# Ten raw weight buffers over the tokens' memory, one weight ring for two stages

## The diff under test

After the last values are projected, the own tokens' high and low parts are copied out of the tokens' memory: the high part by ScalarE to the memory of `lora`, the low part by VectorE to that of `key_direction`. From the third of the 24 late rows on, the rows go to ten raw buffers that stand over the tokens' memory. ScalarE issues rows 2 to 4 once the copies are done, SyncE rows 5 to 7, the memory tokens, the maps' stores and reads, rows 8 to 11, and after the last scatter rows 18 to 23; ScalarE issues rows 12 to 17 in the slots. The first ten rows of the last stage follow in the same ring. One object `Weights` holds the items of both stages, with the same high and low buffers; the last stage adds three raw buffers as before.

```diff
@@ -195,15 +195,19 @@
-    def __init__(self, nc, sem, items, raw_slots, slots):
-        self.nc, self.items, self.R, self.N = nc, items, raw_slots, slots
-        self.w_in = [sem(f"item_in{j}") for j in range(raw_slots)]
+    def __init__(self, nc, sem, items, raw_of, slots):
+        self.nc, self.items, self.raw_of, self.N = nc, items, raw_of, slots
+        self.w_in = [sem(f"item_in{j}") for j in range(max(raw_of) + 1)]
...
-    def take_raw(self, ctx):
-        raw = ctx.enter_context(self.nc.sbuf_tensor("raw_" + str(len(self.items)), [P, self.R, D], F32))
-        self.raw = [raw[:, j, :] for j in range(self.R)]
+    def take_raw(self, ctx, slots):
+        raw = ctx.enter_context(self.nc.sbuf_tensor("raw_" + str(len(self.items)), [P, slots, D], F32))
+        self.raw = [raw[:, j, :] for j in range(slots)]
+    def before(self, n):
+        return [j for j in range(n) if self.raw_of[j] == self.raw_of[n]]
@@ -222,22 +226,22 @@
...
-        if n >= self.R:
-            sp.wait_ge(self.lo_out, n - self.R + 1)
-        sp.dma_start(self.view(self.raw, n % self.R, shape), src).then_inc(self.w_in[n % self.R], 16)
+        if self.before(n):
+            sp.wait_ge(self.lo_out, self.before(n)[-1] + 1)
+        sp.dma_start(self.view(self.raw, self.raw_of[n], shape), src).then_inc(self.w_in[self.raw_of[n]], 16)
...
-        act.wait_ge(self.w_in[n % self.R], 16 * (n // self.R) + 16)
+        act.wait_ge(self.w_in[self.raw_of[n]], 16 * len(self.before(n)) + 16)
...
-        self.nc.scalar.copy(self.parts(n)[0], self.view(self.raw, n % self.R, shape)).then_inc(self.hi_out, 1)
+        self.nc.scalar.copy(self.parts(n)[0], self.view(self.raw, self.raw_of[n], shape)).then_inc(self.hi_out, 1)
...
-        self.nc.vector.tensor_tensor(low, self.view(self.raw, n % self.R, shape), high,
+        self.nc.vector.tensor_tensor(low, self.view(self.raw, self.raw_of[n], shape), high,
@@ -671,42 +675,19 @@
...
-        w_in = tile_rows(d["w_in"][0])
-        items, at = [], {}
-        def item(key, c0):
-            at[key] = len(items)
-            items.append((w_in[:, :, c0:c0 + P], (KT, P), None))
-        def item_of(kind, i):
-            item((kind, i), RW0 + "RKV".index(kind) * D + i * P)
-        for kind, i in (("K", 0), ("R", 0), ("R", 1), ("R", 2), ("R", 3), ("V", 0), ("R", 4), ("R", 5), ("R", 6),
-                        ("R", 7)):
-            item_of(kind, i)
-        for i in range(1, PAIRS):
-            item_of("K", i)
-            item_of("V", i)
-        LATE = [(name, k) for name in ("gate_a", "gate_b", "da") for k in range(KT)]
-        for name, k in LATE:
-            src, c0 = (tile_rows(d["w_da_proj"][0]), 0) if name == "da" else (w_in, GATE0 + D * (name == "gate_b"))
-            at[name, k] = len(items)
-            items.append((src[:, k:k + 1, c0:c0 + D], (1, D), None))
+        split, at, LATE = weights.split, weights.at, weights.LATE
...
-        split = Split(nc, sem, items, 2, 3)
-        split.take_raw(ctx)
-        split.take_parts(ctx)
+        FIRST, PRIMED, BY_ACT = weights.FIRST, weights.FIRST + weights.WINDOW, 6
+        AHEAD = FIRST + 3
...
-        key_at = nc.sbuf_base
...
+        dirn_at = nc.sbuf_base
@@ -745,11 +726,14 @@
-        mem = nc.alloc_sbuf_tensor_at("mem_in_window", [P, MT_, D], F32, offset=key_at)
+        mem = weights.keys
+        own_x = tuple(nc.alloc_sbuf_tensor_at("own_x_" + part, [P, KT, OWN], F32R, offset=offset)
+                      for part, offset in (("high", m.lora_at), ("low", dirn_at)))
         attn_parts = [nc.alloc_sbuf_tensor_at("attn_" + part, [P, KT, OWN], F32R, offset=rate_at + 4 * S * j)
...
         stats, moments, mem_rstd = sb("mem_stats", [P, 2, 6]), sb("mem_moments", [P, 2]), sb("mem_rstd", [P, MT_])
+        own_x_out = sem("own_x_out")
         gate_out, attn_hi, attn_lo, merged = sem("gate_out"), sem("attn_hi"), sem("attn_lo"), sem("merged")
@@ -850,6 +834,11 @@
...
                     split.load(sp, at[LATE[t]])
+            def window_free():
+                split.wait_used(sp, at["V", PAIRS - 1])
+                sp.wait_ge(own_x_out, 2)
             for n in range(at["R", 5] + 1):
@@ -864,8 +853,8 @@
...
                     else:
-                        load_late(2, 4)
-                        sp.wait_ge(feat_ready, 2 * PAIRS)
+                        window_free()
+                        load_late(AHEAD, AHEAD + 3)
                         sp.dma_start(mem[:, :, :], d["mem"][0].rearrange("(t p) n -> p t n", p=P)).then_inc(mem_in, 16)
@@ -873,13 +862,14 @@
...
                     gather(maps_in(n))
+                if i == PAIRS and n % G == G - 1:
+                    load_late(AHEAD + 3, PRIMED)
                 if n % G == 1 and i + 1 < PAIRS:
...
                     scatter(maps_in(n))
-            split.wait_used(sp, at["gate_b", KT - 1])
-            split.wait_used(sp, at["da", KT - 3])
-            late.prefetch(sp)
+            load_late(PRIMED + BY_ACT, len(LATE))
+            weights.prefetch(sp)
         def halves(half):
@@ -959,14 +949,14 @@
...
                         pe.wait_ge(feat_ready, 2 * PAIRS)
+                        pe.wait_ge(own_x_out, 2)
                     else:
...
                 wh, wl = split.parts(n)
-                own = slice(OWN0, S)
-                left = ((attn_parts[0][:, k, :], attn_parts[1][:, k, :]) if name == "da" else
-                        (xh[:, k, own], xl[:, k, own]))
+                high, low = attn_parts if name == "da" else own_x
+                left = (high[:, k, :], low[:, k, :])
                 for half in range(2):
@@ -1372,8 +1362,8 @@
...
                 t = LATE_SLOT.index(slot) if slot in LATE_SLOT else len(LATE)
-                if 4 <= t + 3 < len(LATE):
-                    split.load(act, at[LATE[t + 3]])
+                if PRIMED <= t + PRIMED - 2 < PRIMED + BY_ACT:
+                    split.load(act, at[LATE[t + PRIMED - 2]])
                 if t + 2 < len(LATE):
@@ -1400,13 +1390,17 @@
...
                     act.wait_ge(mem_scaled, part + 1)
-                    a.copy(late.memT[0][:, part * KT // 2:(part + 1) * KT // 2, :], mem_scaled_to[part]).then_inc(mem_hi, 1)
+                    a.copy(weights.memT[0][:, part * KT // 2:(part + 1) * KT // 2, :], mem_scaled_to[part]).then_inc(mem_hi, 1)
             def feature_step(i, slot):
...
                 if i == PAIRS:
+                    if slot == 0:
+                        act.wait_ge(own_x_out, 2)
+                        for t in range(FIRST, AHEAD):
+                            split.load(act, at[LATE[t]])
                     if slot >= AFTER_LAST:
@@ -1433,6 +1427,9 @@
...
                     a.preload_act_table_set("sigmoid_and_others")
+                elif slot == 29 and i + 1 == PAIRS:
+                    act.wait_ge(lora_mm, 4 * PAIRS)
+                    a.copy(own_x[0][:, :, :], xh[:, :, OWN0:S]).then_inc(own_x_out, 1)
                 elif slot == 31 and i + 1 == PAIRS:
@@ -1711,6 +1708,8 @@
...
                     make_key(i, 1)
+                    if i + 1 == PAIRS:
+                        v.tensor_copy(own_x[1][:, :, :], xl[:, :, OWN0:S]).then_inc(own_x_out, 1)
                 elif slot == 35 and i + 1 == PAIRS:
@@ -1883,25 +1882,37 @@
...
-class LateInputs:
+class Weights:
+    FIRST = 2
...
-    RAW = WINDOW + 3
-    def __init__(self, nc, sem, m, d):
+    MORE = 3
+    def __init__(self, nc, ctx, sem, m, d):
...
-        def item(key, src, shape, targets=None):
+        def item(key, src, shape):
...
-            items.append((src, shape, targets))
+            items.append((src, shape, None))
+        w_in = tile_rows(d["w_in"][0])
+        for kind, i in (("K", 0), ("R", 0), ("R", 1), ("R", 2), ("R", 3), ("V", 0), ("R", 4), ("R", 5), ("R", 6),
+                        ("R", 7), *((kind, i) for i in range(1, PAIRS) for kind in "KV")):
+            c0 = RW0 + "RKV".index(kind) * D + i * P
+            item((kind, i), w_in[:, :, c0:c0 + P], (KT, P))
...
+        self.LATE = [(name, k) for name in ("gate_a", "gate_b", "da") for k in range(KT)]
+        matrix("gate_a", d["w_in"][0], GATE0)
+        matrix("gate_b", d["w_in"][0], GATE0 + D)
+        matrix("da", d["w_da_proj"][0])
@@ -1913,7 +1924,21 @@
...
-        self.split = Split(nc, sem, items, self.RAW, 3)
+        window = self.at[self.LATE[self.FIRST]]
+        self.own_from = self.at["ck", 0] + self.WINDOW
+        raw_of = [n % 2 for n in range(window)]
+        ring = [2 + j for j in range(self.WINDOW)]
+        for n in range(window, len(items)):
+            if n == self.own_from:
+                ring = [2 + self.WINDOW + j for j in range(self.MORE)] + ring
+            raw_of.append(ring[0])
+            ring = ring[1:] + ring[:1]
+        self.split = Split(nc, sem, items, raw_of, 3)
+        self.first_at = nc.sbuf_base
+        self.split.take_raw(ctx, 2)
+        self.split.take_parts(ctx)
@@ -1923,38 +1948,35 @@
...
-        self.split.raw = [raw[:, j, :] for j in range(self.WINDOW)]
```

(42 more changed lines are left out.)

## The computation

```python
proj = x @ w_in[l]
da_q, da_k, da_v, rw_cols, gate_cols = _split_cols(proj, IN_SPLITS)
...
y_da = o.reshape(B, S, DA_V) @ w_da_proj[l]
...
y = _rwkv7_recurrence(r_h, heads(decay), k_h, v_h, -kk, kk * a_h)
...
y_rw = (y * g_out) @ w_rw_proj[l]
gate_a, gate_b = _split_cols(gate_cols, (D, D))
mixed = jax.nn.sigmoid(gate_a) * y_da + jax.nn.sigmoid(gate_b) * y_rw
x = _layer_norm(DN_ALPHA * x + mixed @ w_mix_out[l], ln1_g[l], ln1_b[l])
m = _layer_norm(mem, mem_ln_g[l], mem_ln_b[l])
ck, cv = _split_cols(m @ w_ckv[l], (D, D))
```

## Baseline

| | |
|---|---|
| median of 3 runs | 1162.16 us (1161.63 to 1165.41) |
| span of the profiled execution, slowest core | 1162.9 us |
| spans of the eight cores | 1148.9 to 1162.9 us |
| TensorE busy | 1034.0 us, 89% |
| VectorE busy | 607.1 us, 52% |
| ScalarE busy | 502.9 us, 43% |
| GpSimd busy | 258.8 us, 22% |
| read from HBM | 114.61 MB |

### Its profile

How to read it: one execution, slowest core, us unless ns; L and a number is a source line. 1 busy time by engine, 2 the same in 40 slices (tenths; PEclk the granted TensorE clock), 3 DMA queues, 4 the chain that set the end, 5 groups by cost and what they waited for, 6 DMA issues and landing times. The chain is left out here.

```text
span 1162.9 us, 29742 instructions; the slowest of 8 cores (1148.9 to 1162.9 us)
## 1 busy us (share of the span) xinstructions
PE 1034.0 (89%) x11208; PEld 787.0 (68%) x11208; DVE 607.1 (52%) x977; ACT 502.9 (43%) x780; POOL 258.8 (22%) x689
## 2 busy tenths in 40 slices
PE   5999999999599999999999999986775989879995
PEld 4876787878387777767767676754554767657774
DVE  2312345455164555555555554555443567568886
ACT  3211133333263635353535353524333555547774
POOL 1000100000005455445444445554300100000000
PEclk9999999999799999999999999997887899989998
DMA  8511312120244222212121221226553768639991
GB/s 191 176 37 38 77 41 69 39 53 1 55 102 111 41 44 41 43 33 51 32 41 33 46 38 38 41 39 196 154 171 122 249 208 266 204 115 304 304 354 46
DMA packets 147785, 123.34 MB, mean 106 GB/s; under 512 B 71216, under 2 KB 120128, under 8 KB 147648
## 3 DMA queue, kind: packets, MB, share of 16 engines
q1 hardware_dynamic: 142656, 104.22, 32.0%
q10 hardware_dynamic: 2880, 10.49, 3.1%
q0 software_dynamic: 2112, 6.75, 2.4%
HBM read 114.61 MB, written 6.83 MB: 104 GB/s over the span
## 5 line engine op out<-in xcount | busy, mean ns | idle before, releaser
L253 PE MATMUL PS<-x_high,high 128*128 128x512 f32 (+2 forms) x544 | 219.3, 403 | 7.2 <-DVE low L240 7.2
L255 PE MATMUL PS<-x_high,low 128*128 128x512 f32 (+2 forms) x544 | 200.1, 368 | 0.0
L254 PE MATMUL PS<-x_low,high 128*128 128x512 f32 (+2 forms) x544 | 199.9, 367 | 0.0
L240 DVE TENSOR_TENSOR low<-raw,high 128x1024 fp32r<-128x1024 f32 x75 | 92.6, 1234 | 163.0 <-ACT high L234 162.8
L253 PEld LDWEIGHTS PS<-x_high,high 128*128 128x128 f32 x544 | 104.7, 193 | 35.4 <-issue 13.7
L234 ACT CAST high<-raw 128x1024 fp32r<-128x1024 f32 x75 | 78.7, 1049 | 112.2 <-PE PS L255 49.1
L240 DVE TENSOR_TENSOR low<-late_raw,high 128x1024 fp32r<-128x1024 f32 (+1 forms) x91 | 107.6, 1195 | 37.1 <-ACT high L234 35.3
L1855 POOL TENSOR_TENSOR substitution_term<-blocks_inverted,blocks 64x15 f32<-64x15 f32 (+7 forms) x240 | 87.3, 364 | 135.0 <-DMA blocks<-maps_out 102.5
L255 PEld LDWEIGHTS PS<-x_high,low 128*128 128x128 f32 x544 | 104.9, 193 | 17.5
L234 ACT CAST high<-late_raw 128x1024 fp32r<-128x1024 f32 (+1 forms) x91 | 92.9, 1028 | 51.0 <-PE PS L255 50.7
L254 PEld LDWEIGHTS PS<-x_low,high 128*128 128x128 f32 x544 | 105.3, 194 | 10.5 <-issue 0.5
(11 more groups left out here) (290 smaller groups left out, 1922.5 us busy)
## 6 DMA issues: line engine op xcount, KB each, us to landing
raw<-in_w_in SPq DMA_DIRECT2D x55, 512.0 KB, 4.7
late_raw<-in_w_ffn_in SPq DMA_DIRECT2D x31, 512.0 KB, 8.1
late_raw<-in_w_ffn_out SPq DMA_DIRECT2D x16, 512.0 KB, 8.4
late_raw<-in_w_ckv SPq DMA_DIRECT2D x14, 512.0 KB, 7.3
raw<-in_w_in ACTq DMA_DIRECT2D x12, 512.0 KB, 4.0
more_raw<-in_w_ffn_in SPq DMA_DIRECT2D x9, 512.0 KB, 6.9
raw<-in_xT SPq DMA_DIRECT2D x8, 512.0 KB, 9.8
maps_out<-update_maps SPq DMA_DIRECT2D x32, 128.0 KB, 4.1
```

What stands on the lines that cost most here:

```text
L240: self.nc.vector.tensor_tensor(low, self.view(self.raw, n % self.R, shape), high, ALU.subtract).then_inc(self.lo_out, 1)
L253: mm(out, left[0], right[0], start=start, stop=False)
L254: mm(out, left[0], right[1], start=False, stop=False)
L255: return mm(out, left[1], right[0], start=False, stop=stop)
```

## Expected

The prediction took two raw buffers, not TensorE, to bound the last four groups. Of 19 us of TensorE's waits, 4 stay and 1 goes to copies: 14 us gained, 1148 us forecast, range 1138 to 1158.

## On the chip

New time over old: 0.986, so faster.

The changed kernel takes 1146.53 us in the median (1146.28 to 1148.01), beside 1163.79 us for the kernel before, run alongside it (1161.63 to 1178.71). One of the four executions of the kernel before, the one of 1178.71 us, was in the slower of two states that the chip's executions fall in, and it is left out of the ratio. The ratio is 0.986, with a 95% interval of 0.984 to 0.9879: some 16 us less. In the profiled execution the eight cores span 1130.8 to 1146.2 us, before 1148.9 to 1162.9 us.

A forecast was written before the change was run, and what follows sets the result against it.

The forecast's parts named there:

- Where the bound was: Last four groups of the recurrence: two raw buffers are the bound; TensorE, busy 10.1 us of the first twenty, is not.
- 7 us from the early issue: Start of the last four groups: ScalarE issuing the first three rows itself, near 777, should alone bring about 7 us.
- I leave 4 us of waits: Last four groups: of TensorE's 19 us of waits, 4 us stay, for the first row and rows 18 on.
- The rival of the prediction: Last pair's maps: a 6 MB burst delays gather and scatter by 20 us or more, ending at 1167 us; slower, chance 0.05.
- The copies: Own tokens' two copies, on ScalarE and VectorE: some 1.0 and 1.2 us, of which 1 us is on the path.
- Nothing in the next stage: Stage after the recurrence: no change expected, as both kernels ask for its ten rows ahead of it.
- The sum: Whole kernel: 19 us of TensorE's waits, less 4 us left and 1 us for the copies, gives 14 us.

## Review

### Why the time fell by 16 us, and where the prediction was right and where not

**The cause.** The kernel became faster mainly because the 24 late rows no longer wait for one of two raw buffers. From gate A to the memory tokens the mean of the cores fell from 63.2 to 48.8 us. With ten buffers and the early issue undone it was 50.2 us; with two buffers and the early issue it was 63.3 us. Of the 14.4 us, 10.5 are idle time of TensorE, whose waits for split weights went from 7.4 us to none in this stretch. Another 3.9 us are busy time: TensorE stood less, and its granted clock was at 1.2 GHz for 2.5 us of the stretch in place of 13.5 (5.8 us with ten buffers alone, 13.2 us with the early issue alone). The buffers alone took the time to 0.9909 of before (0.9884 to 0.9933), the early issue alone to 0.9977 (0.9944 to 1.0011), both together to 0.986.

**Where the bound was.** The prediction said that two raw buffers, not TensorE, bound the last four groups. From gate A on that holds, by the runs just named. Before gate A the ten buffers alone gained nothing (42.0 us, 40.8 before).

**7 us from the early issue.** The prediction let ScalarE's early issue of the first rows alone bring 7 us. Put alone into the old kernel it shortened its stretch by 5.1 us, and taken out of the new one it cost 4.0 us. What it removes is TensorE's wait for a ScalarE copy that stood behind the late row: 8.2 us in the kernel before, none in the two kernels with the early issue, 8.3 us in the one with ten buffers and without it. In the changed kernel the stretch up to gate A is only 1.6 us shorter than before (39.2 against 40.8). The term was too large, and most of what there was of it was eaten by the next point.

**"I leave 4 us of waits": this is the step that failed.** The prediction counted 10.6 us of waits for split weights and 8.4 us for the copy on core 7, 19 us in all, and let 4 us of them stay, because most later rows would lie ready. They did, but only from gate A on. On that core the waits for split weights came to 15.7 us in the changed kernel; only those for the copy went. One new wait of TensorE took 14.9 us (9 to 15 us on the eight cores), in a stretch where rows 5 to 7 and the memory tokens were issued by SyncE behind a scatter at 783 to 786 us, and rows 8 to 11 behind the landing of the maps' store at 802 us. The first thing it stood at was the memory tokens' DMA, but that alone was not its cause. With their statistics taken 16 slots later ScalarE waited 11.7 us for row 8, and the stretch stayed at 40.0 us; with rows 5 to 7 issued by ScalarE too it waited 14.1 us for row 8, 39.7 us; with rows 8 to 11 sent first it fell to 30.5 us, and 17.2 us were waited for row 18, behind the last scatter. Only sending the maps ahead of rows and tokens shortened the way from the last values to the last stage, to 105.9 us from the 111.1 us of the kernel that it was built on and the 109.7 us of the changed kernel, in one profiled execution each; in the time of the kernel it is not shown. So the wait belongs to SyncE's order: what stands in it behind a round trip of the maps is late, and bulk loads put ahead of the maps make that round trip longer.

The Trainium skill, "DMA: Bandwidth & Descriptors", section "Issuing engines are not separate DMA queues", states that starting DMAs from several engines saves only the time to initiate them. The traces agree for the transfers, which slowed each other down whoever had issued them: SyncE's step behind the maps' store came 3.3 to 4.8 us after the store was issued in the kernel before, 8.7 to 11.6 us in the changed one, and 6.6 us in the mean where the maps were sent first and only ScalarE's rows were ahead of them. What the issuing engine changed here was when a load was issued at all, since SyncE stood at semaphores in between.

**The rival of the prediction.** It named the burst of some 6 MB and its effect on the maps, as the way to a slower kernel, with a delay of 20 us or more. SyncE's wait for that store grew by 6 us in the mean of the cores (4.2 to 10.4), and on core 7 the last reads of the scatter were issued at 831.4 us in place of 826.8. But GpSimd had the inverse that this scatter feeds ready at 839.3 us there, and TensorE first used it at 851.4; on every core at least 11 us lay between the two. So the gain from the buffers stood.

**The copies.** The two copies of the own tokens took 1.06 us on ScalarE and 0.82 us on VectorE, beside the 1.0 and 1.2 us of the prediction; whether any of it lies on the path, for which it took 1 us, no run shows.

**Nothing in the next stage.** The prediction expected no change there, since both kernels ask for its first ten rows ahead of it. That reason holds: on core 7 the changed kernel asked for them at 836.8 us in place of 864.0, and TensorE's idle time in the last stage did not fall (35.8 us before, 36.4 after, in the mean). The stage itself took 256.2 us in the profiled execution, 5.9 less than before, all of it busy time (226.3 to 219.8 us), and that is the clock: every core of the kernel before had 30 to 84 us of the stage at a granted clock of 0.81, no core of the changed kernel any. Core 3 ran the feed-forward matmuls in 59.13 us busy at 0.86 before and in 53.81 us at 1.00 after. The buffers are not shown to be the reason, because kernels with the new last stage ran at 0.81 on two or four cores in two other executions, and one with the old stage ran at 1.00 on four. Why it is granted in one execution and not in another stays open. The measured gain does not hang on this execution: two kernels with the same ten buffers, and the memory statistics taken later, took 0.9875 and 0.9864 of the kernel before in another set of runs.

The Trainium skill, "TensorE: Matmul & The Clock Gate", Part 1, describes a peak-current limit that takes a whole die to 13/16 of the clock once three of its cores run dense matmuls. The level agrees with the 0.81; that it takes the whole die does not, as in one execution core 1 stood at 0.81 and core 2 of the same die at 1.00 in the same part, and in the changed kernel's profile all eight cores ran it at 1.00.

**The sum.** 14 us were forecast and 16 measured, and the range held, but not by the terms given: that the two are so close is luck. By the profiled executions, in the mean of the cores: from ScalarE's last pass over the projected values to the last stage's first matmul TensorE's idle time fell by 10.3 us (41.0 to 30.7), less than the 14 (on core 7, from which they were counted, by 8.1). Its busy time fell by 5.5 us (84.5 to 79.0) for the same matmuls, as its clock was at 1.2 GHz for 33 us in place of 43: the prediction quoted the low clock and gave it no term. The last stage became 5.9 us shorter by its clock; and this execution reached the last values 4.4 us later than the one before. That last part is not the change's: five other kernels that share its code up to there reach that point at 764.5 to 767.9 us, the kernel before at 767.8 us. A wait of 9 to 15 us that was not foreseen, waits behind 862 us that the 19 us at stake left out (4.9 us for split weights on core 7, gone in the changed kernel), and a clock that was not counted on nearly cancelled.

### What to carry to other kernels

When a prefetch gets more buffers, list each queue's whole order around it, waits included: a load that stands behind a round trip through DRAM is as late as that round trip, however many buffers are free. Send the short transfers that a chain waits for ahead of the bulk, and let the bulk be issued by a queue that does not stand at the chain's semaphores; here that second step gained nothing alone (111.3 and 111.1 us), as four rows still stood behind the maps. And when a stall is named by one wait, ask what the engine would stand at next: here removing the memory tokens uncovered row 8, and removing row 8 uncovered row 18.

### What the runs showed of the hardware

Within one execution, cores of one die ran the same 260 matmuls at a mean granted clock of 0.81 and of 1.00, 60.6 and 53.7 us of busy time. Two stores of 128 KB, issued at once behind 2.5 MB of loads of the same queue and with more under way from ScalarE, had landed 15.8 us after the end of their issue (781.6 to 797.4); in the kernel before, issued 8 us after the last of 2 MB of loads, they took 3.3 to 4.8 us. In one execution of the changed kernel SyncE needed 1.4 us to issue three loads of 512 KB on core 3 and 5.6 us on core 1.
